# Windowed attention: unscaled exponentials turned by transposes, heads multiplied by spread inverse sums

**Profile.** One profiled execution on the slowest core, in us unless ns is written; L12 is line 12 of the kernel. 1 busy time (PEld: TensorE's weight loads), 2 busy tenths in 40 slices (PEclk: granted clock), 3 DMA queues, 4 the chain that ended last, 5 costly groups with the idle time before them and its releaser, 6 DMA issues. The chain is left out here.

```text
span 763.1 us, 11434 instructions; the slowest of 8 cores (759.6 to 763.1 us)
## 1 busy us (share of the span) xinstructions
PE 739.8 (97%) x4182; PEld 668.0 (88%) x4182; DVE 515.4 (68%) x1043; ACT 408.9 (54%) x718; POOL 455.5 (60%) x298
## 2 busy tenths in 40 slices
PE   6999999899999999999999999999998899999996
PEld 4878877499999999999999999999667799999994
DVE  3468998693698888888882211156744678888664
ACT  4656777552254444444444322225665579888543
POOL 1588996575488777755536454548732556564641
PEclk9999999999999999999999999999999899999999
DMA  8521121023243333333333333346402457777771
GB/s 247 162 57 55 56 82 57 27 83 113 85 135 114 111 120 119 116 112 111 104 104 109 120 103 114 113 124 181 139 1 70 152 167 266 233 266 242 196 233 36
DMA packets 28248, 96.07 MB, mean 126 GB/s; under 512 B 3139, under 2 KB 5187, under 8 KB 28194
## 3 DMA queue, kind: packets, MB, share of 16 engines
q1 hardware_dynamic: 28050, 94.68, 40.0%
q0 software_dynamic: 144, 0.68, 0.3%
HBM read 94.67 MB, written 0.68 MB: 125 GB/s over the span
## 5 line engine op out<-in xcount | busy, mean ns | idle before, releaser
L399 POOL TENSOR_TENSOR w_lo<-raw_pieces,w_hi 128x1024 fp32r<-128x1024 f32 (+1 forms) x140 | 331.8, 2374 | 240.1 <-ACT w_hi L884 239.7
L884 ACT ACTIVATE w_hi<-raw_pieces 128x1024 fp32r<-128x1024 f32 (+1 forms) x178 | 183.8, 1036 | 89.5 <-PE bank L557 55.2
L555 PE MATMUL bank<-x_hi_lo,w_hi 128*128 128x426 f32 (+1 forms) x456 | 165.2, 362 | 0.0
L556 PE MATMUL bank<-x_hi_lo,w_hi 128*128 128x426 f32 (+1 forms) x456 | 163.8, 359 | 0.0
L557 PE MATMUL bank<-x_hi_lo,w_lo 128*128 128x426 f32 (+1 forms) x456 | 163.7, 359 | 0.0
L560 PE MATMUL bank<-x_hi_lo,w_hi 128*128 128x332 f32 (+1 forms) x413 | 116.4, 353 | 1.1 <-DVE x_hi_lo L1576 1.1
L561 PE MATMUL bank<-x_hi_lo,w_lo 128*128 128x166 f32 (+1 forms) x413 | 100.6, 244 | 0.0
L555 PEld LDWEIGHTS bank<-x_hi_lo,w_hi 128*128 128x128 f32 x456 | 85.8, 188 | 5.2 <-issue 1.2
L557 PEld LDWEIGHTS bank<-x_hi_lo,w_lo 128*128 128x128 f32 x456 | 85.9, 188 | 4.5
L556 PEld LDWEIGHTS bank<-x_hi_lo,w_hi 128*128 128x128 f32 x456 | 85.9, 188 | 3.9
L560 PEld LDWEIGHTS bank<-x_hi_lo,w_hi 128*128 128x128 f32 x413 | 79.7, 193 | 3.1 <-DVE x_hi_lo L1576 1.7
(11 more groups left out here) (157 smaller groups left out, 1348.7 us busy)
## 6 DMA issues: line engine op xcount, KB each, us to landing
raw_pieces<-pieces SPq DMA_DIRECT2D x162, 512.0 KB, 3.6
raw_pieces<-pieces SPq DMA_DIRECT2D x16, 384.0 KB, 3.9
x_now<-x_t SPq DMA_DIRECT2D x8, 227.0 KB, 10.6
dist_sb<-distance SPq DMA_DIRECT2D x1, 884.5 KB
y_t<-x_now SPq DMA_DIRECT2D x8, 83.0 KB, 2.6
tables_sb<-tables POOLq DMA_DIRECT2D x1, 432.5 KB, 9.7
mask_sb<-token_mask POOLq DMA_DIRECT2D x1, 227.0 KB, 8.7
```

The costliest lines, as they stand in the source:

```text
L399: pool.tensor_tensor(WL[:, p % RING, 0:n], raw[:, p % RAW, 0:n], WH[:, p % RING, 0:n].bitcast(F32), ALU.subtract).then_inc(w_lo[False], 1)
L555: pe.matmul(out, wh, x[:, 0], start=first, stop=False)
L556: pe.matmul(out, wh, x[:, 1], start=False, stop=False)
L884: act.activation(WH[:, p % RING, 0:n], raw[:, p % RAW, 0:n], ACT.Copy).then_inc(w_hi, 1)
```

**Starting point.**

- time, median of 3 (lowest to highest): 766.11 us (765.59 to 767.18)
- the profiled execution's own time; its span: 764.87 us; 763.1 us
- PE / DVE / ACT / POOL busy: 97% / 68% / 54% / 60%
- PE idle 552.1 to 553.99 us, ahead of the scores of pass 2, last third: 1.93 us, ended by DVE L1557
- granted TensorE clock, 556 to 558 us: 0.50 (1.00 before 555 and after 559)
- first eviction L1164 of passes 1 and 2 starts: 559.13 us, 568.03 us
- weighing of values, passes 0 and 1, begins: 554.78 us, 564.63 us
- steps 4 to 7 of the projection wait for the last heads (DVE L1576): 1.09 us, until 581.17 us

**Task.**

```python
m = jnp.maximum(jnp.max(scores, -1, keepdims=True), sink_l)
p = jnp.exp(scores - m)
probs = (p / (jnp.sum(p, -1, keepdims=True) + jnp.exp(sink_l - m))).astype(x.dtype)
out = jnp.einsum('bngrqk,bnkgd->bnqgrd', probs, vb)
return out.reshape(B, S, N_HEADS * HEAD_DIM) @ w_o
```

**Modification.** The exponentials go through plain transposes, unscaled. The inverse sums are copied along 64 columns, and six small products per pass lay them over the heads' channels, in the same rotation of three banks (now 7 uses a pass). VectorE copies that to SBUF and multiplies the weighed heads in their bank by it, before ScalarE and VectorE split them. The order of work on ScalarE and VectorE is changed around this: exponentials and biases of pass `n + 2` are spread around the heads of pass `n`. The projection's first four steps move behind the last weighing. Four semaphores take the place of one (left out below).

```diff
@@ -180,7 +180,8 @@
             vT = sb("v_t", [P, 2, T], where=a)
             V = sb("v_rows", [KCH, 6, NKV * HD], where=a)
             probs = sb("probs", [ROWS, 3, 6, KEYS + 1], where=a)
-            inv_diag = sb("one_over_sum_diagonals", [ROWS, 2, 6, ROWS], where=a)
+            inv_by_head = sb("one_over_sum_by_head", [P, 3 * ROWS], where=a)
+            inv_rows = sb("one_over_sum_rows", [ROWS, 2, 6, HD], where=a)
             probs_T = sb("probs_t", [KCH, 2, 6, GROUP * QT], where=a)
         H2 = sb("h_hi_lo", [P, 2, FT, T], F32R)
         HH, HL = H2[:, 0], H2[:, 1]
@@ -806,20 +810,35 @@
                                    kT[rows, rr, 1 + QT * i:1 + QT * i + KEYS], start=True, stop=True)
                 mm.then_inc(score_done, 1)
 
+            def turn_bank_free(u):
+                if u >= 3:
+                    n, e = (u - 3) // 7, (u - 3) % 7
+                    pe.wait_ge(*((inverses_kept, n + 1) if e == 6 else (probs_T_kept, 6 * n + e + 1)))
+
             def turn_probs(n, j, s):
 
-                u, (c0, m) = 6 * n + 2 * j + s, CHUNKS[j]
+                u, (c0, m) = 7 * n + 2 * j + s, CHUNKS[j]
                 if j == 0 and s == 0:
-                    pe.wait_ge(probs_ready, n + 1)
+                    pe.wait_ge(exp_ready, 6 * (n + 1))
                 if u == 2:
                     pe.wait_ge(q_kept, KT)
-                if u >= 3:
-                    pe.wait_ge(probs_T_kept, u - 2)
+                turn_bank_free(u)
                 for f0, rows in SPANS:
-                    e = 3 * s + f0 // ROWS
-                    mm = pe.matmul(bank[TURN_PROBS[u % 3]][0:m, f0:f0 + rows], probs[0:rows, n % 3, e, c0:c0 + m],
-                                   inv_diag[0:rows, n % 2, e, 0:rows], start=True, stop=True)
+                    mm = pe.transpose(bank[TURN_PROBS[u % 3]][0:m, f0:f0 + rows],
+                                      probs[0:rows, n % 3, 3 * s + f0 // ROWS, c0:c0 + m], ident[0:rows, 0:rows])
                 mm.then_inc(probs_turned, 1)
+
+            def spread_inverses(n):
+
+                u = 7 * n + 6
+                pe.wait_ge(inverses_ready, n + 1)
+                turn_bank_free(u)
+                for f0, rows in SPANS:
+                    for s in range(2):
+                        mm = pe.matmul(bank[TURN_PROBS[u % 3]][s * HD:(s + 1) * HD, f0:f0 + rows],
+                                       inv_rows[0:rows, n % 2, 3 * s + f0 // ROWS, :], ident[0:rows, 0:rows],
+                                       start=True, stop=True)
+                mm.then_inc(inverses_spread, 1)
 
             def weigh_values(n, j):
 
@@ -827,6 +846,7 @@
                 m = CHUNKS[j][1]
                 if n >= 1 and j == 0:
                     pe.wait_ge(att_lo, n)
+                    pe.wait_ge(att_hi, n)
                 pe.wait_ge(probs_T_kept, 6 * n + 2 * j + 2)
                 for s in range(2):
                     kv = 2 * rr + s
@@ -862,12 +882,10 @@
                     turn_probs(n, j, 1)
                     if n + 2 < NPAIRS:
                         scores(n + 2, j)
-                if n == NPAIRS - 1:
-                    for k in range(GROUP):
-                        step(k)
+                spread_inverses(n)
                 for j in range(3):
                     weigh_values(n, j)
-            for k in range(GROUP, KT):
+            for k in range(KT):
                 step(k)
             projection(3, G_O, B_O, NQ, x_at(0, NQ), ffn_first(1, NQ))
             ffn(1, NQ, None)
@@ -1130,7 +1148,7 @@
 
             def heads_high(n):
                 i, rr = PAIRS[n]
-                act.wait_ge(av_done, n + 1)
+                act.wait_ge(heads_ready, n + 1)
                 act.activation(XH[:, GROUP * rr:GROUP * (rr + 1), QT * i:QT * (i + 1)],
                                bank[HEADS_BANK][:, 0:GROUP * QT].rearrange("p (r t) -> p r t", t=QT),
                                ACT.Copy).then_inc(att_hi, 1)
@@ -1151,21 +1169,20 @@
 
             exponents(1, 0, 2)
             for n in range(NPAIRS):
-                if n >= 1:
-                    heads_high(n - 1)
                 if n >= 2:
                     act.wait_ge(av_done, n - 1)
                 for j, (c0, m) in enumerate(CHUNKS):
                     if n == 0 and j >= 1:
                         exponents(1, 2 * j, 2 * j + 2)
                     for s in range(2):
-                        u = 6 * n + 2 * j + s
-                        act.wait_ge(probs_turned, u + 1)
-                        act.activation(probs_T[0:m, n % 2, 2 * j + s, :], bank[TURN_PROBS[u % 3]][0:m, 0:GROUP * QT],
+                        act.wait_ge(probs_turned, 6 * n + 2 * j + s + 1)
+                        act.activation(probs_T[0:m, n % 2, 2 * j + s, :], bank[TURN_PROBS[(7 * n + 2 * j + s) % 3]][0:m, 0:GROUP * QT],
                                        ACT.Copy).then_inc(probs_T_kept, 1)
                 if n + 2 < NPAIRS:
-                    exponents(n + 2)
-            heads_high(NPAIRS - 1)
+                    exponents(n + 2, 0, 2)
+                heads_high(n)
+                if n + 2 < NPAIRS:
+                    exponents(n + 2, 2, 6)
             load_table(ACT.Silu)
             projection(3, B_O)
             ffn(1, NQ)
@@ -1565,9 +1582,19 @@
                 dve.wait_ge(exp_ready, 6 * (n + 1))
                 dve.wait_ge(dve_step, step(dve.reciprocal(srec[:, n % 3, :], ssum[:, n % 3, :])))
                 if n >= 2:
-                    dve.wait_ge(probs_turned, 6 * (n - 1))
-                dve.tensor_tensor(inv_diag[:, n % 2, :, :], ident[0:ROWS, None, 0:ROWS].to_broadcast((ROWS, 6, ROWS)),
-                                  srec[:, n % 3, :, None].to_broadcast((ROWS, 6, ROWS)), ALU.mult).then_inc(probs_ready, 1)
+                    dve.wait_ge(inverses_spread, n - 1)
+                dve.tensor_copy(inv_rows[:, n % 2, :, :], srec[:, n % 3, :, None].to_broadcast((ROWS, 6, HD))
+                                ).then_inc(inverses_ready, 1)
+
+            def normed_heads(n):
+
+                both = slice(0, GROUP * QT)
+                dve.wait_ge(inverses_spread, n + 1)
+                dve.tensor_copy(inv_by_head[:, both], bank[TURN_PROBS[(7 * n + 6) % 3]][:, both]).then_inc(inverses_kept, 1)
+                dve.wait_ge(inverses_kept, n + 1)
+                dve.wait_ge(av_done, n + 1)
+                heads = bank[HEADS_BANK][:, both]
+                dve.tensor_tensor(heads, heads, inv_by_head[:, both], ALU.mult).then_inc(heads_ready, 1)
 
             def heads_low(n):
                 i, rr = PAIRS[n]
@@ -1593,11 +1620,14 @@
             for n in range(NPAIRS):
                 if n + 1 < NPAIRS:
                     normalise(n + 1)
-                if n >= 1:
-                    heads_low(n - 1)
                 if n + 2 < NPAIRS:
-                    biased(n + 2)
-            heads_low(NPAIRS - 1)
+                    biased(n + 2, (0,))
+                normed_heads(n)
+                if n + 2 < NPAIRS:
+                    biased(n + 2, (1,))
+                heads_low(n)
+                if n + 2 < NPAIRS:
+                    biased(n + 2, (2,))
             projection(3, G_O, B_O, NQ, PAD + Q0)
             ffn(1, NQ)
 
```

More of the change, by code:

```diff
@@ L300, in build_program @@
         exp_ready = sem("exp_ready")
-        probs_ready = sem("probs_ready")
+        inverses_ready = sem("one_over_exp_sums_by_row_ready")
+        inverses_spread = sem("one_over_exp_sums_laid_over_channels")
+        heads_ready = sem("heads_normed")
+        inverses_kept = sem("one_over_exp_sums_by_head_kept")
         probs_turned = sem("probs_turned")
```

**After the run.** The kernel now needs 0.55% more time.

| | before | after |
|---|---|---|
| time, median (lowest to highest) | 765.85 us (765.22 to 767.18), 4 runs | 770.18 us (769.90 to 771.68), 4 runs |
| ratio of the times, 95% interval | | 1.0055 (1.0042 to 1.0068), 3.2 to 5.2 us slower |
| the profiled execution's own time; its span | 764.87 us; 763.1 us | 771.68 us; 769.6 us |
| PE / DVE / ACT / POOL busy | 97 / 68 / 54 / 60% | 96 / 67 / 53 / 59% |

What follows compares the result with a forecast made beforehand. TensorE's order of work in attention, and what ScalarE and VectorE release to it, set the end; passes of -0.3, +1.5, +3.4 and -0.5 us make +4.1, plus 0.2 for the clock: 770.4 us, range 767.6 to 773.4.

Steps and rivals of the forecast that it cites:

- The chain to the first eviction: In attention after weighing ends: ScalarE's first eviction starts 4.1 us later, against 1.3 us (second pass) and 1.6 us (third) before.
- the second pass: Second of attention's four passes: claimed to go from 8.7 to 10.2 us, +1.5 us.
- Transposes halve the turning: TensorE's turning of exponentials: one instruction instead of two, about 0.11 us each, saving 18 a pass, about 1.9 us.
- Spreading the inverse sums: Added TensorE work in each attention pass: six small products, 12 instructions, about 1.3 us.
- TensorE's gain a pass: TensorE in each attention pass: instructions saved less spread products added, claimed only 0.6 us.
- The third pass: Third attention pass: from 5.84 to about 9.2 us, +3.4 (4.7 until first bank free, three turns, spread, weighing 1.9).
- the clock's price: TensorE in attention: longer idling may bring back the halved clock once more, +0.2 us.
- The first pass: First of attention's four passes: claimed 0.3 us shorter.
- The last pass with the steps: Last attention pass with its projection steps: -0.5 us, as all eight steps follow the weighing and hide a wait.
- The sum: All four attention passes together: +4.1 us, plus 0.2 us for the clock, giving 770.4 us for the kernel.
- The other side: Whole kernel: if evictions keep up, only TensorE's gain and the hidden wait count, 763.5 us; faster by over 0.2%: 0.06.
- the hidden wait: Before the projection's last steps: the 1.09 us wait for the heads' low part, claimed hidden by steps following the weighing.

**Why the prediction was right in size, and where its terms were off.**

The main cause: the changed kernel takes 770.18 us instead of 765.85 because VectorE and ScalarE now serve the finished heads before they have prepared the next scores. ScalarE's evictions of turned exponentials stand behind exponentials that wait for biases; TensorE has three banks, fills them, and waits 3.33 us in the third pass, and its clock then falls to half, for 2.6 us more. With the new arithmetic and the moved steps kept and only the order put back, the kernel was faster than before (ratio 0.9948, 0.9928 to 0.9968); with the old arithmetic and only the new order, slower (1.0051, 1.0032 to 1.0070). In attention, by the median core, the order cost 8.0 us (40.92 for 32.96), and the rest of the change gave back 3.0 (32.96 for 35.97).

- **The chain to the first eviction (multiply the heads, bias, split, bias, exponentiate), forecast at 4.1 us after the weighing.** Right to 0.3 us: 3.86 us in the second pass (558.60 to 562.46) and 3.85 us in the third.
- **Transposes halve the turning.** Right: 18 instructions a pass for 36, still 0.11 us each.
- **Spreading the inverse sums, forecast at 1.3 us a pass.** Wrong in size: the weighing begins 0.61 us after the twelve instructions do (581.26 to 581.87). TensorE's gain a pass is thus 1.3 us, not 0.6. This is 0.7 us, as much as the second pass fell short of its forecast (9.47 us for up to 10.2). With the old order the second pass fell from 8.22 to 6.83 us, and the third, where ScalarE's evictions also count, from 5.84 to 5.10 us.
- **The third pass, forecast at 9.2 us plus 0.2 us for the clock.** The mechanism was right, the clock's price was not: the pass took 10.53 us, and 2.6 us of it are the halved clock. Without that it would have been 7.9 us: 4.3 us until the first bank was free (forecast 4.7), and 3.6 us from there, where the cheaper spreading saves 0.7. The parts that the forecast names (4.7, three turns of 0.33, 1.3 and 1.9 us) add up to 8.9 us, not 9.2. I had priced a second fall of the clock as a small chance; it fell on all eight cores.
- **The first pass, forecast 0.3 us shorter.** Wrong: 0.7 us longer by the median. Where the clock stayed up it took 9.35 us, 0.9 shorter than before, but on five of eight cores it fell, and there it took 10.98. No fall there had been forecast beyond the one that the slowest core had before.
- **The last pass with the steps, forecast 0.5 us shorter.** Mis-sized: 1.6 us shorter. The moved steps alone gave 1.1 us on the old kernel (11.67 to 10.54); the other 0.5 us came with the new arithmetic (to 10.06).
- **The sum, +4.1 us, with the clock +4.3, and 770.4 us.** Measured 770.18 us, but that it is so close is luck. By the medians attention took 4.95 us more, and two errors cancel in it: the clock cost 4.2 us (1.6 in the first pass, 2.6 in the third), where 0.2 were forecast, and everything else together 0.8 us, where 4.1 were. Between the slowest cores, where the clock fell in the first pass both before and after, attention took 3.5 us more: 2.6 for the clock, 0.8 for the rest.
- **The other side, 763.5 us if the evictions kept up.** Its terms, 0.6 us four times and the hidden wait of 1.1, give 762.6 us. That case came true when the old order was put back: by its ratio 761.9 us, 8.2 us under the changed kernel by the two ratios, close to the 8.0 us between the two in attention.

What isn't settled: how the cost of the order divides between the biases behind the multiplication, the low part between the biases, and the exponentials split around the heads on ScalarE. Only the whole order was tried.

**What to carry to other kernels.**

An engine that works in order should first do what another engine's buffers wait for. Before a stream is reordered, list what stands behind each wait and which banks fill meanwhile; here four biases that had been done before the weighing ended were put behind it, and the first eviction came 3.9 instead of 1.0 us after the weighing. Most of this is the order: with no multiplication of the heads it still came after 3.4 us. Ready work moved behind the last producer (four projection steps) was worth the wait that it covers: 1.1 us for a wait of 1.1 in the old kernel, 2.1 us for one of 1.7 with the new arithmetic in the old order. A stop of TensorE is priced with the slow stretch behind it, which here nearly doubled it (2.6 us on 3.3).

**What the runs showed of the hardware.**

- A product of two fp32 operands shows as two instructions, a transpose of fp32 as one, of the same length: 36 and 18 a pass at 0.11 us, with 114 stationary and 111 moving columns. The spread products, with 64 stationary and 111 moving, follow each other every 0.05 us (12 in 0.61 us). The width of the stationary side differs in the row, and in the code the spread products alternate between the two halves of the output's partitions; neither was varied to show which is the cause.
- The clock fell after waits of 3.3 us on every core. After waits of 1.7 us ahead of the projection's last steps it fell on all eight cores of the changed kernel with the steps put back (core 6: 0.50 from 586 us on), but on three of eight with the new arithmetic alone; on core 2 of that kernel it stayed at 1.00 after 1.71 us. After waits of 1.88 us in the third pass, with the old arithmetic in the new order, it fell on five of eight. So the length of the stop didn't decide it alone.
- In the first pass it fell on 25 of 32 cores in the four kernels with transposes, and on 5 of 24 in the three with diagonal products (one execution each, told by the pass's length, 10.86 us or more for 9.35, and 11.1 or more for 10.22). The wait ahead of the last scores is about 2 us in both. The turning before it takes TensorE 1.9 us less with transposes; whether that or the kind of instruction makes the difference wasn't tried.
